# Grouped convolution on four token phases, and local attention in two sweeps, in a four-layer streaming encoder

**Profiler page.** The page is one execution under the profiler, slowest core; times in us unless marked ns, Lnnn a source line. Parts: engine busy times, 40 slices in busy tenths (PEclk is TensorE's granted clock), DMA queues, the critical chain, the costliest instruction groups (busy, mean ns, idle before and its releaser), DMA issues.

```text
span 2734.0 us, 51522 instructions; the slowest of 8 cores (2728.8 to 2734.0 us)
## 1 busy us (share of the span) xinstructions
PE 2550.8 (93%) x17208; PEld 1466.4 (54%) x17208; DVE 1161.0 (42%) x3467; ACT 1218.6 (45%) x3097; POOL 340.0 (12%) x454
## 2 busy tenths in 40 slices
PE   5789999999999999999899999999899999999896
PEld 3444455554445555556455655556555655556564
DVE  3402565555224026665523313655532413556525
ACT  3221567456342126755634213674544223664621
POOL 0001000000341100000034110000024110000042
PEclk9899999999999999999999999999999999999998
DMA  8277222103875742320297673231079683220265
GB/s 217 38 154 124 35 40 41 32 9 57 200 203 115 121 77 40 49 40 2 52 215 183 130 128 61 34 55 24 19 158 220 129 148 63 49 48 17 43 150 167
DMA packets 115887, 251.89 MB, mean 92 GB/s; under 512 B 23216, under 2 KB 72560, under 8 KB 114096
## 3 DMA queue, kind: packets, MB, share of 16 engines
q0 software_dynamic: 38768, 134.53, 31.0%
q1 hardware_dynamic: 56128, 82.21, 10.2%
q10 hardware_dynamic: 20736, 31.86, 3.1%
HBM read 337.53 MB, written 46.10 MB: 140 GB/s over the span
## 4 chain that ended last, share of the span: by engine, by line
PE 79%; DMA 7%; DVE 7%; issue 4%; ACT 2%; POOL 0%; SPq 0%; DVEq 0%; ACTq 0%; POOLq 0%
PE ps L962 39%; PE ps L1127 14%; PE ps L1084 8%; DMA xscr<-ru 2%; DMA ru<-xscr 2%; PE ps L982 2%; PE ps L1003 2%; PE ps L949 2%; PE ps L1005 2%; DVE rd L1490 2%; DVE hT L1415 1%; DMA ring<-w_mv_r 1%; PE ps L936 1%; PE ps L1033 1%; PE ps L1114 1%
## 5 line engine op out<-in xcount | busy, mean ns | idle before, releaser
L962 PE MATMUL ps<-hT,ring 128*128 128x448 bf16 (+8 forms) x6912 | 1257.3, 340 | 15.1 <-DVE hT L1415 9.5
L962 PEld LDWEIGHTS ps<-hT,ring 128*128 128x128 bf16 x6912 | 665.0, 98 | 550.6 <-issue 55.3
L1127 PE MATMUL ps<-gy,ring 128*128 128x448 bf16 (+6 forms) x3072 | 536.4, 337 | 0.0
L1127 PEld LDWEIGHTS ps<-gy,ring 128*128 128x128 bf16 x3072 | 301.1, 98 | 235.9 <-issue 3.2
L1280 ACT ACTIVATE rp<-rd,nm 128x193 bf16<-128x193 f32 x608 | 271.0, 450 | 88.0 <-DVE nm L1490 87.8
L1490 DVE CUSTOM_DVE_ANT_0 rd<-ps,rd,nsink 128x192 f32<-128x192 f32 x608 | 217.1, 414 | 111.9 <-PE ps L982 89.9
L1084 PE MATMUL ps<-ru,rd 128*128 128x384 bf16 (+3 forms) x1488 | 263.9, 335 | 0.0
L1462 DVE SCALAR_TENSOR_TENSOR gy<-th,ps 128x448 bf16<-128x448 f32 (+6 forms) x192 | 111.7, 582 | 339.0 <-ACT th L1258 338.6
L711 POOL DMA_DIRECT2D ring<-w_in_r x152 | 81.7, 537 | 1244.7 <-PE ps L962 921.1
L740 POOL TENSOR_TENSOR rq<-rq,rp 128x384 f32<-128x384 f32 (+6 forms) x180 | 197.3, 1096 | 307.7 <-ACT rp L1378 237.4
L1258 ACT ACTIVATE th<-ps 128x448 f32<-128x448 f32 (+6 forms) x192 | 98.2, 512 | 301.9 <-PE ps L962 297.8
(11 more groups left out here) (177 smaller groups left out, 2313.9 us busy)
## 6 DMA issues: line engine op xcount, KB each, us to landing
ring<-w_in_r POOLq DMA_DIRECT2D x152, 512.0 KB, 6.2
ring<-w_out_r POOLq DMA_DIRECT2D x64, 512.0 KB, 7.3
xscr<-ru ACTq DMA_DIRECT2D x48, 224.0 KB, 6.6
gy<-memT SPq DMA_DIRECT2D x20, 512.0 KB, 8.0
ru<-xscr SPq DMA_DIRECT2D x48, 192.0 KB, 6.4
ring<-w_mk_r POOLq DMA_DIRECT2D x16, 512.0 KB, 7.1
ring<-w_mv_r POOLq DMA_DIRECT2D x16, 512.0 KB, 8.3
ru<-xscr SPq DMA_DIRECT2D x32, 224.0 KB, 7.6
```

The costliest lines, as they stand in the source:

```text
L962: mm = e.matmul(ps[:, 0:n], lhsT=w[:, kc * 128:(kc + 1) * 128], rhs=hT[:, kc, t0:t0 + n], start=(kc == 0), stop=(kc == KC - 1))
L1127: mm = e.matmul(ps[:, 0:n], lhsT=w[:, kc * 128:(kc + 1) * 128], rhs=gy[:, kc, t0 - 128:t0 - 128 + n], start=(x == 0), stop=(x == KC - 1))
```

**Old kernel.**

| what | value |
|---|---|
| time, median of 3 runs | 2730.41 us (2728.78 to 2789.62) |
| the profiled execution: time, span of its slowest core | 2735.54 us, 2734.0 us |
| busy: TensorE, VectorE, ScalarE, GpSimd | 93%, 42%, 45%, 12% |
| chain that ended last: TensorE, DMA, VectorE, issue, ScalarE | 79%, 7%, 7%, 4%, 2% |
| granted TensorE clock, mean of the 8 cores | 0.979 to 0.982 of full speed |

**Computes.**

```python
def mixer_layer(x, conv_left, swa_fn, mem_k, mem_v, ...):      # 4 layers, D = 2048
    h = rms_norm(x, norm_g)
    z = h @ w_in                                    # 4864 columns
    a_val, a_glu, a_gate, bq, bk, bv, b_gate, cq, c_gate = jnp.split(z, pts, axis=-1)
    u = a_val * jax.nn.sigmoid(a_glu)               # 512 channels
    c = causal_dwconv(jnp.concatenate([conv_left, u], axis=1), conv_w, conv_b)   # width 31, by channel
    c = jax.nn.silu(layer_norm(c, conv_ln_g, conv_ln_b)) @ w_pw + b_pw
    y_a = c * jax.nn.silu(a_gate)
    o_b, new_k, new_v = swa_fn(bq, k, v)            # 16 heads x 64, window of 128, chunks of 64
    y_b = o_b * jax.nn.silu(b_gate)
    y_c = mem_attention(cq, mem_k, mem_v) * jax.nn.silu(c_gate)   # 4 heads x 128, 256 memory tokens
    return x + jnp.concatenate([y_a, y_b, y_c], axis=-1) @ w_out, ...
```

**Modification.** The convolution takes 32 channels (a group) instead of 128: the four residues of the token number modulo 4 (phases) lie on four blocks of 32 partitions, and a 128x128 matrix of taps maps four phases of input to four of output, so a group takes 9 matmuls over a quarter of the tokens, the sample's 12 columns included. GLU results are staged (`ust`) and moved into the phase layout (`u4`) by 16 transfers a tile on the SP queue; the sample has 16 more (`samp`). The matrices are built from host-made taps, by GpSimd for every third group and by VectorE for the others, in six buffers. ScalarE takes three of a group's four phases from PSUM and VectorE one, with a stride of four in SBUF. Layer norm starts after the last group, and its last tile is 32 columns wider.

Local attention goes through all chunks for the first half of the heads, then for the second; the queries and gates of the second half, the memory queries and gates, and last the GLU units fill both attentions, memory attention now following in the same loop. Memory keys and values (`mk`, `mv`) are part of that filling. Four gate units stand among the convolution groups, eight in the layer norm. VectorE copies the half tile of the turned weights that was ScalarE's second piece, after ScalarE's first is done. Another constant matrix is reused for the RMS norms with a scale of 0.25.

```diff
+    taps = np.zeros((L, 4, 32, NG, ND, 4), np.float32)
+    cw = f(conv_w).reshape(L, 31, NG, 32)
+    for a in range(4):
+        for d in range(ND):
+            for b in range(4):
+                k = 30 + a - b - 4 * d
+                if 0 <= k <= 30:
+                    taps[:, a, :, :, d, b] = cw[:, k].transpose(0, 2, 1)
+    taps = taps.reshape(L, 128, NG * ND * 4)
...
-    return [(c, half) for c in range(2 * (l + 1), 24) for half in range(2)] + [("s", 0)]
+    return [(c, half) for half in range(2) for c in range(2 * (l + 1), 24)] + [("s", 0)]
...
-    fill = [x for c in range(4) for i in range(3) for x in (unit(4 + c, i), unit(c, i))]
...
+    fill = []
+    for k, m in enumerate(list(range(18, 22)) + list(range(26, 30))):
+        fill += [unit(m, i) for i in range(3)] + ([("mk", k - 1)] if 1 <= k < 5 else [("mv",)] if k == 6 else [])
     fill += [unit(m, i) for m in list(range(30, 34)) + list(range(34, 38)) for i in range(3)]
+    fill += [x for c in range(4) for i in range(3) for x in (unit(4 + c, i), unit(c, i))]
+    items = [("qk", a) for a in range(len(swa_items(l)))] + [("mqk", u) for u in range(len(mem_items(l)))]
...
+        if s > n_swa and made < NDG:
+            st.append(("dg", made))
+            made += 1
...
+    st += [("dg", k) for k in range(made, NDG)]
+
+    g = [unit(8 + c, i) for i in range(3) for c in range(4)]
+    for k in range(NG):
+        st.append(("conv", k))
+        if k == 1:
+            st.append((mult[items[n - 1][0]], items[n - 1][1]))
+        if k + NDG < NG:
+            st.append(("dg", k + NDG))
+        if k % 4 == 2:
+            st.append(g.pop(0))
+    st += [("lnc", 0), g.pop(0), ("lna", 0), ("lnb", 0), ("lnc", 1), g.pop(0), ("lna", 1), ("lnm", 0), ("lnb", 1)]
+    st += [g.pop(0), ("lnd", 0), ("lnc", 2), g.pop(0), ("lnm", 1), ("lna", 2), ("lnb", 2), ("pw", 0), ("lnd", 1), g.pop(0), ("lnm", 2)]
+    st += [("pw", 1), ("lnd", 2), g.pop(0), g.pop(0), g.pop(0), ("pw", 2)]
...
+    def build_taps(e, l, g, done):
+
+        e.wait_ge(p_exp, exp_count(ATT[("qk", l, len(swa_items(l)) - 1)]))
+        e.wait_ge(cache_land, 96 * (l + 1))
+        e.wait_ge(cast_land, 48)
+        if g >= NDG:
+            wait_full(e, ("conv", l, g - NDG))
+        e.tensor_tensor(out=dgs[g % NDG], in0=ident4[:].unsqueeze(1).to_broadcast([128, ND * 4, 32]),
+                        in1=taps[:, g * ND * 4:(g + 1) * ND * 4].unsqueeze(2).to_broadcast([128, ND * 4, 32]), op=ALU.mult).then_inc(done, 1)
+
+    def conv_rows(l, g, b):
+
+        lo = 32 * (g % 4)
+        return cvo[lo:lo + 32, g // 4, 0:main_count(l) + 48].rearrange("p (s b) -> p s b", b=4)[:, :, b]
...
+                elif kind == "in" and kind_of(s[2]) == "val":
+                    c, i = s[2], s[3]
+                    t0, n = tiles_of(l, c)[i]
+                    k = val_no[s]
+                    n4 = n // 4
+                    w = n4 - 4 if i == 2 else n4
+                    u0 = (t0 - main_start(l) + 32) // 4
+                    wait_freed(e, ("in", l, c, i))
+                    if c == 0 and i == 0:
+                        e.wait_ge(kv_st[0], 48 * (l + 1))
+                        e.wait_ge(kv_st[1], 48 * (l + 1))
+                    for q in range(4):
+                        for a in range(4):
+                            e.dma_start(out=u4[32 * a:32 * a + 32, 4 * c + q, u0:u0 + w],
+                                        in_=ust[k % 2][32 * q:32 * q + 32, a * n4:a * n4 + w]).then_inc(u_land[k % 2], 16)
+                    if c == 3 and i == 2:
+                        us = (main_count(l) + 32) // 4
+                        e.wait_ge(us_old, l + 1)
+                        e.wait_ge(us_new, l + 1)
+                        for q in range(4):
+                            for a in range(4):
+                                e.dma_start(out=u4.rearrange("p (c q) s -> p c q s", q=4)[32 * a:32 * a + 32, :, q, us:us + 12],
+                                            in_=samp[32 * q:32 * q + 32, :, a, :]).then_inc(us_land, 16)
...
+                        e.wait_ge(t_half, half_no[(l, s[2])] + 1)
...
-                    for k in range(31):
-                        mm = e.matmul(ps[:, 0:np_], lhsT=dgs[c % 2][:, k, :], rhs=uT[:, c, t0 - 30 + k:t0 - 30 + k + np_], start=(k == 0), stop=(k == 30))
...
+                    if g == 0:
+                        e.wait_ge(us_land, 256 * (l + 1))
+                    if g % 4 == 0:
+                        k = 12 * l + 3 * (g // 4) + 3
+                        e.wait_ge(u_land[0], 256 * ((k + 1) // 2))
+                        e.wait_ge(u_land[1], 256 * (k // 2))
+                    e.wait_ge(dgp_set if on_pool(g) else dg_set, dg_count(l, g))
+                    ps = begin(("conv", l, g))
+                    w = dgs[g % NDG].rearrange("p (d b) c -> p d (b c)", b=4)
+                    for d in range(ND):
+                        mm = e.matmul(ps[:, 0:n], lhsT=w[:, d, :], rhs=u4[:, g, 8 - d:8 - d + n], start=(d == 0), stop=(d == ND - 1))
+                    mm.then_inc(full(("conv", l, g)), 1)
...
-                        o = swa_keys(l, a)[2]
-                        e.activation(out=x[:, 0:512], in_=ps[:, 0:512], func=AF.Copy)
-                        e.activation(out=x[o:o + 64, 512:1024], in_=ps[o:o + 64, 512:1024], func=AF.Copy).then_inc(freed(key), 1)
+                        e.activation(out=x[:, 0:512], in_=ps[:, 0:512], func=AF.Copy).then_inc(freed(key), 1)
...
-                    e.activation(out=cvo[:, c, t0 - 128:t0 - 128 + n], in_=ps[:, 0:n], func=AF.Identity, bias=P_[:, 32 + c:33 + c], scale=0.5).then_inc(freed(key), 1)
+                    for b in range(3):
+                        if b == 2:
+                            e.wait_ge(conv_d, NG * l + g + 1)
+                        mm = e.activation(out=conv_rows(l, g, b), in_=ps[32 * b:32 * b + 32, 0:n], func=AF.Identity,
+                                          bias=P_[32 * b:32 * b + 32, 32 + g:33 + g], scale=0.5)
...
-                        e.scalar_tensor_tensor(out=uT[:, m, t0:t0 + n], in0=x[:, 0:n], scalar=1.0, in1=ps[:, 0:n], op0=ALU.add, op1=ALU.mult).then_inc(freed(key), 1)
+                        k = val_no[s]
+                        if k >= 2:
+                            e.wait_ge(u_land[k % 2], 256 * (k // 2))
+                        e.scalar_tensor_tensor(out=ust[k % 2][:, 0:n].rearrange("p (a s) -> p s a", a=4), in0=x[:, 0:n].rearrange("p (s a) -> p s a", a=4),
+                                               scalar=1.0, in1=ps[:, 0:n].rearrange("p (s a) -> p s a", a=4), op0=ALU.add, op1=ALU.mult).then_inc(freed(key), 1)
...
+                elif kind == "tp" and swa_items(l)[s[2]][0] != "s":
+                    no = ATT[("qk", l, s[2])]
+                    o = swa_keys(l, s[2])[2]
+                    wait_freed(e, ("t", no))
+                    ps = psb[bank[("t", no)][0]][:, :].bitcast(BF16)
+                    if no >= 2:
+                        pv_wait(e, no - 2)
+                    e.tensor_copy(out=pt[no % 2][o:o + 64, 512:1024], in_=ps[o:o + 64, 512:1024]).then_inc(t_half, 1)
...
+                    ps = wait_full(e, ("conv", l, g))
+                    e.tensor_scalar(out=conv_rows(l, g, 3), in0=ps[96:128, 0:n], scalar1=0.5, scalar2=P_[96:128, 32 + g:33 + g],
+                                    op0=ALU.mult, op1=ALU.add).then_inc(conv_d, 1)
```

More of the change, by code:

```diff
@@ L19 @@
 NCH = 38
-NPAR = 172
+NPAR = 60
+NG = 16
+ND = 9
 EPS = 1e-6
@@ L74, in prepare @@
         params[l, :, 16:32] = pc(mem_norm_g[l], 16)
[L75 to L80, removed]
+        params[l, :, 32:48] = np.tile(np.asarray(conv_b[l], np.float32).reshape(NG, 32).T, (4, 1))
+        params[l, :, 48:52] = pc(conv_ln_g[l], 4)
+        params[l, :, 52:56] = pc(conv_ln_b[l], 4)
+        params[l, :, 56:60] = pc(b_pw[l], 4)
+    taps = np.zeros((L, 4, 32, NG, ND, 4), np.float32)
[7 more added lines that the diff above has]
+    taps = taps.reshape(L, 128, NG * ND * 4)
     fparams = np.ascontiguousarray(pc(final_norm_g, 16))
@@ L112, in prepare @@
     ident = np.eye(128, dtype=np.float32)
+    ident4 = np.ascontiguousarray(np.tile(np.eye(32, dtype=np.float32), (4, 1)))
     in_maps = []
@@ L176, in assemble @@
     return (y_prompt, y_sample, nk_p, nv_p, nc_p, nmk_p, nmv_p, nk_s, nv_s, nc_s)
+NDG = 6
 def main_start(l):
@@ L255, in plan @@
         st += [("vtok", g) for g in range(1, len(value_groups(l)))] + [unit(m, i) for i in (1, 2) for m in (14, 15, 16, 17)]
[L256 to L268, removed]
-    fill = [x for c in range(4) for i in range(3) for x in (unit(4 + c, i), unit(c, i))]
-    fill += [unit(m, i) for m in list(range(30, 34)) + list(range(34, 38)) for i in range(3)]
[L272 to L275, removed]
+    g = [unit(m, i) for m in range(22, 26) for i in range(3)]
+    for k, u in enumerate(g):
+        st.append(u)
+        if l == 0 and k % 2 == 0 and k < 8:
+            st.append(("msq", k // 2))
+        if l == 0 and k >= 8:
+            st.append(("mem", k - 8, l))
+        if l > 0 and k % 3 == 2:
```

(81 more changed lines are left out.)

191 lines of the change are left out of this document (97 added, 94 removed).

**After the run.** The kernel now needs 6.7% more time.

The changed kernel is slower: 2922.72 us, median of 4 runs (2895.47 to 3117.8), against 2732.54 us. Some executions ran with a lower clock on one half of the chip and took longer; apart from these medians and this range, the times and ratios from here on leave them out. The ratio is 1.0668, with a 95% interval of 1.056 to 1.0775. The profiled execution took 2895.47 us.

The account below looks back on a forecast made before the run. The prediction took TensorE, busy for 93% of the span, to bound the kernel and summed 2730 - 199 + 80 + 20 - 10 = 2621 us. It predicted 2615 us, range 2560 to 2690.

Parts of the forecast that it names:

- The matmuls that go: Convolution on TensorE: 278.7 us of matmuls become about 80 us, so some 199 us leave the path.
- The pause after the last GLU value: Before the first convolution group: about 17 us a layer waiting for transfers; with half-speed matmuls after it, 80 us in all.
- The layer norm, which can no longer start among the convolution tiles: Layer norm: its waits, 24.5 + 5.0 us before, grow by some 5 us a layer, 20 us.
- The half copy on VectorE and the extra filling units: Local attention: remove about 10 of the 19.0 us for which the turned weights are waited for.
- the strongest way to the other side: GLU transfers: 1 us an issue holds tiles at 16 us, closing wait 36 us: about 2730 us; within 2% had 0.12.

**Why the prediction was wrong.**

The forecast was 2615 us and faster; measured were 2922.72 us, 6.7% slower. **The main cause is the way of the GLU tiles into the phase layout: 16 issues a tile on one queue, with the GLU tiles last before the convolution.** With 4 issues a tile instead of 16, for the same bytes and in the same order of work, the kernel took 2740.88 us instead of 2895.47: 154.6 us of a loss that is 159.9 us between the profiled executions (2735.54 and 2895.47). No run moved the GLU tiles to an earlier place, so what the place adds by itself is not shown.

Point by point, as the forecast counted:

- **The matmuls that go, 199 us.** Right in kind, nearly in size: the convolution's busy time fell from 278.7 to 94.0 us, by 184.7. TensorE's whole busy time fell by only 141.5, since its other matmuls, as many as before, took 43.2 us longer at a lower clock: memory attention ran at a granted clock of 0.87 to 0.96, and at 0.98 to 1.00 before. Waits cost twice: in the closing waits (TensorE before the first convolution group, until the last transfers land), with TensorE idle, the granted clock fell to 0.55 (the second layer's mean), most of the way to the lower of its two levels, 1.2 GHz, and the first 18 convolution matmuls after one took 4.25 us where 18 later ones took 3.04.
- **The pause after the last GLU value, 17 us a layer, 80 us in all with the slow restart.** This is the step that failed. It counted only the last tile's 16 issues and the sample's 16, at 0.4 us each, an estimate below the 0.63 and 1.61 us that it had read for issues on that queue, and it took the queue to be free when the last tile came. An issue took 0.59 us (median), and in the first layer the 192 issues ran without a pause for 130.36 us, 10.9 us a tile; with a quarter of the issues a tile came every 8.6 us. So the queue was behind when the last tile came: as TensorE ran out of work, 34 issues were left, 22.89 us, and then the sample's 16, 10.34 us. The pause was 32 to 37 us a layer, 140.3 us in all.
- **The same queue before the pause, not counted.** VectorE waited 114.4 us for staging buffers that were still being sent, and as it works in order, it gave the memory softmax weights late (TensorE waited 61.3 us for them); TensorE stood idle for 73.4 us in memory attention. With a quarter of the issues that idle time was 13.4 us. The forecast left this out of its sum, but named it as the strongest way to the other side, at 1 us an issue: a closing wait of 36 us and 2730 us, not faster. The mechanism was right, and it came at 0.59 us already. That the closing wait met 36 us is chance: the issues were cheaper, and 50 of them were left where it counted 32. And 2730 us assumed that nothing else was lost.
- **The layer norm, which can no longer start among the convolution tiles, 20 us.** Mis-sized: TensorE's idle time there went from 29.6 to 84.4 us, and in the convolution groups 28.4 us stand against 11.7 in the stretch that held the convolution before. Taking eight gate units of TensorE out of the layer norm left its stretches at 241.0 us over the four layers (244.1 with them): the chain of VectorE and ScalarE sets most of it. The groups are held by evictions: three on ScalarE of 0.82 us, 2.45 us a group, against 1.55 us of matmuls. Before, the first means and normalisations ran under the convolution; now all wait for the last group.
- **The half copy on VectorE and the extra filling units, 10 us gained.** Wrong in sign. TensorE's wait for the local softmax weights rose from 19.0 to 51.9 us; with the copy back on ScalarE alone it was 13.0, local attention 31.8 us shorter and the kernel 22.3 us faster (2873.14). So the rest of the change did take 6 us off this wait, and the copy added 38.9. The row that the forecast drew on already named VectorE as what those waits end on.
- **The strided accesses, not priced.** A GLU tile cost VectorE 2.04 us (0.59 without the sorting into phases). Taken out alone, all strides gave about 32 us, and hardly any of it at the GLU tiles, where VectorE waited for the transfers instead. With fewer issues and no strides the kernel took 2697.97 us in the median, 1.3% under the kernel before (2732.2 us on that chip): the two account for the slowdown. They do not account for the whole way to the forecast. In that kernel TensorE is busy for 178.0 us less than before, where the forecast had 199, and idle for 134.1 us more, where it had 90; its closing waits, 63.3 us, are about what the forecast allowed, so what is left lies in other stages, local attention with the half copy and the layer norm among them, and was not taken apart.

The forecast's sum treated TensorE as the bound throughout and laid the waits on top. After the change three stages of a layer are bound by something else: memory attention by the SP queue, the groups by ScalarE's evictions, the layer norm by the chain of VectorE and ScalarE. When the gate units were moved to cover the closing wait, it fell from 140.3 to 31.5 us and the kernel took 2900.98 us, no less than before that edit: the idle time only moved to other stages.

The Trainium skill, page "Perfetto Trace Analysis", section "What "DMA-bound" means", lists the issuing sequencer, recognised by a track that is solid with transfers, as one of the things a kernel can be bound by. The trace agrees: in the first layer 192 issues stand in a row for 130.36 us. For that case the page recommends large descriptors; here fewer issues, with the same bytes and row lengths, gave 154.6 us.

**What to carry to other kernels.**

Price a transfer by its issues as well as by its landing: multiply the number of issues by the measured time of one on that queue, and compare it with the pace at which the tiles come. When matmul time is taken out of a stage, add up what every other engine has to do in that stage for the same tile; the largest sum is the new pace. And before work is moved to another engine, look up which engine the waits of that stage end on.

**What the runs showed of the hardware that was not expected.**

These issues on the SP queue took the same median time whatever they moved: 591 ns for 32 partitions and 5 to 8 KB, 602 ns for 128 partitions and 20 to 32 KB, 601 ns for the sample's 3 KB. Not every issue there costs that: two others in the kernel before took 0.63 and 1.61 us. The transfers of 32 partitions landed in 1.8 us at the median. The Trainium skill, page "DMA: Bandwidth & Descriptors", section "Issuing engines are not separate DMA queues", calls the time that a sequencer needs to start a transfer usually small relative to the transfer; for these small ones it was a third of the landing, and in a row of issues it was what counted.

The cost of a stride was large: VectorE's GLU tile took 2042 ns with its output elements sorted into four runs and 593 ns in order; ScalarE's 32-partition eviction took 817 ns when every element landed 16 bytes after the last, and 516 ns side by side. The Trainium skill, page "SBUF — State Buffer", section "Door 1: The DMA port swizzle (why `[64,N]` ≈ `[32,N]`)", has SBUF lines of 16 bytes and a penalty for each access that crosses to a new one, which fits the eviction.
